# The routing of the next head in three pieces, between single pairs of rows

**Profiler page.** The page is one execution under the profiler, slowest core; times in us unless marked ns, Lnnn a source line. Parts: engine busy times, 40 slices in busy tenths (PEclk is TensorE's granted clock), DMA queues, the critical chain, the costliest instruction groups (busy, mean ns, idle before and its releaser), DMA issues.

```text
span 1948.1 us, 18739 instructions
## 1 busy us (share of the span) xinstructions
PE 1573.2 (81%) x4844; PEld 896.2 (46%) x4844; DVE 1389.6 (71%) x3352; ACT 413.4 (21%) x817; POOL 796.5 (41%) x618
## 2 busy tenths in 40 slices
PE   5989999987888895888888887776766777767787
PEld 4867888783444452444445443332222233323332
DVE  4179944347888768777777787776776777777777
ACT  3333333322444211111111111111111111111111
POOL 2432444414333645554444443343433344443342
PEclk9999999988999997999989997888888888888889
DMA  3221322379989886999999999998989899999998
GB/s 116 88 75 65 97 88 96 123 268 375 375 327 355 334 341 248 366 372 372 382 374 385 384 384 403 373 386 340 387 358 380 351 382 383 373 384 386 368 386 344
DMA packets 94141, 602.63 MB, mean 309 GB/s; under 512 B 10352, under 2 KB 12784, under 8 KB 28528
## 3 DMA queue, kind: packets, MB, share of 16 engines
q0 software_dynamic: 73728, 536.90, 68.8%
q1 hardware_dynamic: 20336, 64.88, 9.5%
HBM read 599.65 MB, written 2.10 MB: 309 GB/s over the span
## 4 chain that ended last, share of the span: by engine, by line
PE 31%; DVE 27%; issue 25%; POOL 7%; DMA 6%; ACT 3%; DVEq 1%; POOLq 0%; SPq 0%
PE banks L729 26%; DVE arena L1408 10%; POOL w_lo L1003 5%; DMA arena<-in_uv,eidx 5%; DVE ireg L1417 3%; POOL arena L1060 2%; ACT kiT L972 1%; PE banks L661 1%; DVE tokmaj L1408 1%; DVE maskreg L1408 1%; PE banks L490 1%; PE banks L491 1%; PE banks L492 1%; DVE ireg L1377 1%; DVE kiT L1380 1%
## 5 line engine op out<-in xcount | busy, mean ns | idle before, releaser
L729 PE MATMUL banks<-arena,ireg 128*128 128x512 f32 x2048 | 1017.0, 655 | 312.4 <-DVE ireg L1417 312.3
L1060 POOL DMA_INDIRECT arena<-in_uv,eidx x512 | 562.6, 1099 | 767.7 <-PE banks L729 631.1
L729 PEld LDWEIGHTS banks<-arena,ireg 128*128 128x128 f32 x2048 | 422.1, 211 | 878.9 <-issue 535.4
L1408 DVE CUSTOM_DVE_ANT_0 arena<-arena,tokmaj 128x1024 f32<-128x1024 f32 x288 | 341.1, 1220 | 18.0 <-issue 14.8
L972 ACT ACTIVATE kiT<-kiT 128x2 f32<-128x2 f32 (+1 forms) x258 | 52.5, 203 | 1110.5 <-DVE kiT L1408 1110.5
L1003 POOL TENSOR_TENSOR w_lo<-arena,w_hi 128x1024 fp32r<-128x1024 f32 x61 | 148.3, 2432 | 237.2 <-ACT w_hi L757 237.2
L1417 DVE TENSOR_SCALAR ireg<-cst,kiT 128x128 f32<-128x128 f32 x512 | 177.8, 405 | 93.3 <-ACT kiT L972 87.7
L1435 DVE TENSOR_TENSOR arena<-banks,arena 128x1024 f32<-128x1024 f32 x32 | 39.2, 1225 | 170.7 <-PE banks L729 170.7
L490 PE MATMUL banks<-x_hi,w_hi 128*128 128x512 f32 x328 | 128.8, 393 | 0.0
L492 PE MATMUL banks<-x_hi,w_lo 128*128 128x512 f32 x328 | 127.7, 389 | 0.0
L491 PE MATMUL banks<-xn_lo,w_hi 128*128 128x512 f32 x328 | 127.7, 389 | 0.0
(11 more groups left out here) (194 smaller groups left out, 1757.5 us busy)
## 6 DMA issues: line engine op xcount, KB each, us to landing
arena<-in_w_units SPq DMA_DIRECT2D x105, 512.0 KB, 3.4
arena<-in_uv,eidx POOLq DMA_INDIRECT x512, 9.4
arena<-in_x SPq DMA_DIRECT2D x4, 512.0 KB, 7.6
arena<-in_x SPq DMA_DIRECT2D x1, 2048.0 KB, 12.5
out_h<-arena SPq DMA_DIRECT2D x1, 1536.0 KB, 5.3
vreg<-in_keys_t SPq DMA_DIRECT2D x8, 128.0 KB, 9.2
arena<-in_rows SPq DMA_DIRECT2D x1, 512.0 KB, 13.3
kreg<-in_rows SPq DMA_DIRECT2D x1, 512.0 KB, 11.7
```

What stands on the lines that cost most here:

```text
L729: ins = pe.matmul(banks[:, 4 + 2 * pair + s, :], diag[:, k % DIAGS, :], slots[:, slot(k), D + s * 512:D + (s + 1) * 512], start=(k == 0), ...
L1060: pool.indirect_dma_start(slots[:, slot(k), :], None, uv, bass.IndirectOffsetOnAxis(eidx[:, i % 2, k:k + 1], 0)).then_inc(row_in[slot(k)], 16)
L1408: dve.tensor_tensor_reduce(out=dotjunk(i, k), in0=slots[:, slot(k), 0:D], in1=token, scale=1.0, scalar=0.0, op0=ALU.mult, op1=ALU.add, acc ...
```

**Old kernel.**

| | us |
|---|---|
| median of the timed runs | 1946.96 |
| the profiled execution's own time | 1949.94 |
| its span | 1948.1 |
| TensorE busy (matmul) | 1573.2 (81%) |
| VectorE busy | 1389.6 (71%) |
| ScalarE busy | 413.4 (21%) |
| GpSimd busy | 796.5 (41%) |
| DMA engines, mean share, 1200 to 1400 us | 0.93 |
| the 32 additions at the end of a head, first and last start | 490.8 and 1943.8 |
| idle time of VectorE ahead of these 32 additions | 170.7 |

**Task.**

```python
def block(xc):
    q = (xc @ peer_wq).reshape(TOKEN_BLOCK, PEER_HEADS, 2, PEER_HALF)
    s1 = jnp.einsum('thd,hnd->thn', q[:, :, 0], peer_k1)
    s2 = jnp.einsum('thd,hnd->thn', q[:, :, 1], peer_k2)
    v1, i1 = lax.top_k(s1, PEER_TOPK)
    v2, i2 = lax.top_k(s2, PEER_TOPK)
    cand = (v1[..., :, None] + v2[..., None, :]).reshape(TOKEN_BLOCK, PEER_HEADS, 256)
    cidx = (i1[..., :, None] * N_KEYS + i2[..., None, :]).reshape(TOKEN_BLOCK, PEER_HEADS, 256)
    top_s, pos = lax.top_k(cand, PEER_TOPK)
    eidx = jnp.take_along_axis(cidx, pos, axis=-1)
    g = jax.nn.softmax(top_s, axis=-1)
    ue, ve = peer_u[eidx], peer_v[eidx]
    act = jax.nn.gelu(jnp.einsum('td,thkd->thk', xc, ue), approximate=False)
    return jnp.einsum('thk,thkd->td', g * act, ve)
```

**Change tried.** Before, the rows of a head were handled four at a time (dots and diagonals of two pairs), with route_keys behind the second pair and route_pairs and route_experts together behind the fourth. After, the loop runs over single pairs: route_keys stands behind the first pair, route_pairs behind the second, route_experts behind the third. Side work stays behind every second pair. On ScalarE the exponential stands behind the second pair's GELU in place of the fourth's, ahead of that quarter's side work. The addition at the head's end is moved into a function of its own, unchanged. GELU still takes two dots at once, and single ones in the last four rows of the last head, as before.

```diff
--- before.py
+++ after.py
@@ -356,9 +356,9 @@
         ch_dve = sem("ch_dve")
 
         block = ctx.enter_context(nc.Block())
-        def gelu_groups(i, q):
-
-            return [[k] for k in range(4 * q, 4 * q + 4)] if i == ITERS - 1 and q == 3 else [[4 * q, 4 * q + 1], [4 * q + 2, 4 * q + 3]]
+        def gelu_groups(i, j):
+
+            return [[2 * j], [2 * j + 1]] if i == ITERS - 1 and j >= 6 else [[2 * j, 2 * j + 1]]
 
         def for_all_iterations(eng, body, enter=None, leave=None):
 
@@ -966,22 +966,24 @@
                 act.activation(sc.rearrange("p a n -> p (a n)"),
                                scores[:, (i + 1) * 2 * NKEY:(i + 2) * 2 * NKEY] if isinstance(r, int) else
                                scores[:, bass.ds((r + (i + 1)) * (2 * NKEY), 2 * NKEY)], ACT.Copy).then_inc(r_in, 1)
-                for q in range(4):
-                    for ks in gelu_groups(i, q):
+                for j in range(PTOP // 2):
+                    q = j // 2
+                    for n_gelu, ks in enumerate(gelu_groups(i, j)):
                         act.wait_ge(dot_done, r * PTOP + (i * PTOP + ks[-1] + 1))
                         act.activation(gel[:, ks[0]:ks[-1] + 1], dots[:, ks[0]:ks[-1] + 1], ACT.Gelu).then_inc(gel_done, 1)
-                    if q == 1:
+                    if j == 1:
                         act.wait_ge(r_max, r + (i + 2))
                         act.activation(gprob[:, (i + 1) % 2, :], best, ACT.Exp, bias=gstat[:, 0:1],
                                        accum_out=gstat[:, 1:2]).then_inc(r_exp, 1)
-                    if i < I_QUERY:
-                        side(4 * i + q)
-                    elif i < I_QUERY + PH:
-                        h = i - I_QUERY
-                        if q in (1, 2):
-                            side_query_out(r, h, q - 1)
-                        if q in (0, 1):
-                            split_weights2(r, U_QUERY2 + q, wq2_in[q], h)
+                    if j % 2 == 1:
+                        if i < I_QUERY:
+                            side(4 * i + q)
+                        elif i < I_QUERY + PH:
+                            h = i - I_QUERY
+                            if q in (1, 2):
+                                side_query_out(r, h, q - 1)
+                            if q in (0, 1):
+                                split_weights2(r, U_QUERY2 + q, wq2_in[q], h)
 
             for_all_iterations(act, experts)
 
@@ -1394,12 +1396,21 @@
                 first_scores_out(n)
             ROUTE_LINKS = 11 + 6 + 10
 
+            def add_sum(r, i):
+
+                dve.wait_ge(row_free, r * PTOP + (PTOP * (i + 1) + RING))
+                pair = i % 2 if i >= I_QUERY else 0
+                blk = resid[:, i // PH, :].rearrange("p (h c) -> p h c", h=2)
+                dve.wait_ge(acc_free, r + (i + 2))
+                dve.tensor_tensor(blk, banks[:, 4 + 2 * pair:6 + 2 * pair, :], blk, ALU.add).then_inc(acc_free, 1)
+
             def experts(r, i):
                 token = xn0 if i < PH else xn_tok[:, i // PH, :]
                 if i in (0, PH):
                     dve.wait_ge(xn_ready, NT if i else 1)
-                for q in range(4):
-                    for n_gelu, ks in enumerate(gelu_groups(i, q)):
+                for j in range(PTOP // 2):
+                    q = j // 2
+                    for n_gelu, ks in enumerate(gelu_groups(i, j)):
                         for k in ks:
                             n = i * PTOP + k
                             dve.wait_ge(row_in[slot(k)], r * 32 + 16 * (2 * i + k // RING + 1))
@@ -1408,31 +1419,29 @@
                             dve.tensor_tensor_reduce(out=dotjunk(i, k), in0=slots[:, slot(k), 0:D], in1=token,
                                                      scale=1.0, scalar=0.0, op0=ALU.mult, op1=ALU.add,
                                                      accum_out=dots[:, k:k + 1]).then_inc(dot_done, 1)
-                        dve.wait_ge(gel_done, r * 8 + (8 * i + 2 * q + n_gelu + 1))
-                        if q == 0 and n_gelu == 0:
+                        dve.wait_ge(gel_done, r * 8 + (8 * i + j + max(0, j - 6) * (i == ITERS - 1) + n_gelu + 1))
+                        if j == 0:
                             dve.wait_ge(r_done, r + (i + 1))
                         for k in ks:
                             n = i * PTOP + k
                             dve.wait_ge(row_free, r * PTOP + (n + 1 + RING - DIAGS))
                             dve.tensor_scalar(diag[:, k % DIAGS, :], ident, gel[:, k:k + 1], gprob[:, i % 2, k:k + 1],
                                               ALU.mult, ALU.mult).then_inc(diag_done, 1)
-                    if q == 0:
+                    if j == 0:
                         dve.wait_ge(r_in, r + (i + 2))
                         dve.nop(nofuse=True)
                         route_keys()
-                    if q == 1:
+                    if j == 1:
                         link.upto(link.count)
                         route_pairs()
+                    if j == 2:
                         route_experts((i + 1) % 2, r + (i + 2))
-                    if i < I_QUERY:
-                        side(4 * i + q)
-                    elif i < I_QUERY + PH and q >= 2:
-                        side_scores_out(r, i - I_QUERY, q - 2)
-                dve.wait_ge(row_free, r * PTOP + (PTOP * (i + 1) + RING))
-                pair = i % 2 if i >= I_QUERY else 0
-                blk = resid[:, i // PH, :].rearrange("p (h c) -> p h c", h=2)
-                dve.wait_ge(acc_free, r + (i + 2))
-                dve.tensor_tensor(blk, banks[:, 4 + 2 * pair:6 + 2 * pair, :], blk, ALU.add).then_inc(acc_free, 1)
+                    if j % 2 == 1:
+                        if i < I_QUERY:
+                            side(4 * i + q)
+                        elif i < I_QUERY + PH and q >= 2:
+                            side_scores_out(r, i - I_QUERY, q - 2)
+                add_sum(r, i)
 
             for_all_iterations(dve, experts, lambda rr: link.enter(rr, 2 * ROUTE_LINKS), link.leave)
 
```

**Predicted.** A chain through VectorE, TensorE and ScalarE was taken to set the late heads' pace. The terms summed as 1947 - 21 + 24 + 18 = 1968 us; half the net gave 1958 us, range 1926 to 1986.

**After the run.** New time over old: 1.0126, so slower.

The changed kernel takes 1974.21 us (median of 4 runs, 1966.41 to 1981.75) beside 1947.51 us of the kernel before (4 runs, 1946.84 to 1956.15): a ratio of 1.0126, 95% interval 1.0077 to 1.0176. It is slower, by 1.3%, and the interval lies clear of 1. The profiled execution took 1972.58 us, its span is 1970.8 us.

A forecast was written before the change was run, and what follows sets the result against it.

The forecast's parts named there:

- the halving of the net: Whole kernel: since waits overlap and TensorE may hide part, half of the net was taken, 1958 us instead of 1968.
- the late heads: 18 heads without side work: TensorE's final run starts 3.3 us earlier; gain 1.2 us each, 21 us.
- the query heads: 8 heads: weight split moves behind the routing's maximum, to about 14 us; 3 us more DMA idle each, 24 us.
- the attention term: 6 attention heads: the third pair's diagonals and the pieces behind them come later; about 3 us a head, 18 us lost.
- The case against it: Clock holds in every late head (36 us gained), one quarter's slack absorbs side work: 1920 us; chance of faster 0.27.
- GpSimd waits for that split before it issues the gather of row 8: Query heads: the later split holds this gather, where DMA share already dips to 0.80; 3 us a head.
- The shift of ScalarE's work: Attention heads: ScalarE's side work moves between the exponential and the third pair's GELU; about 3 us a head.

The follow-up runs named there:

- the fastest kernel: The changed kernel with both weight splits early and route_experts behind the fourth pair in heads 6 to 13: 1917.33 us, 0.9866 of before.

**Why the prediction was right on the whole and wrong in its parts.**

**The main cause.** The change makes the kernel slower because each of the eight query heads takes 51.7 us instead of 47.0, 38.2 us in all, against 15.2 us gained in the eighteen heads without side work. Two parts of the new order lengthen a query head, and each is enough by itself. First, ScalarE's weight splits fall behind an exponential that waits for the routing; GpSimd, which subtracts with that weight ahead of the next gathers, idles 13.95 us instead of 6.49, TensorE waits 4.33 us for the same weight, and in the head that was read the DMA engines stand still for a whole window of 4 us (share 0.00). Second, the last piece of the routing, route_experts, stands ahead of the fourth pair of rows, so TensorE gets rows 6 and 7 late, and the query product queued behind row 7 no longer runs while VectorE routes but inside the head's last run. In the changed kernel itself the first part hides the second: TensorE is so late from its wait for the weight that it runs rows 4 to 7 in one piece. With the weights early it is route_experts that it waits for (4.09 us ahead of row 6), and row 7 is done 31.5 us into the head in both. With only the splits taken out of the way the kernel took 1.0114 of before, with only route_experts put back behind the fourth pair 1.0105, and with both 0.9866, all beside 1.0126 of the change. In the last of these the splits stand earlier than they did before the change, and a query head takes 45.5 us in place of 47.0. That the early splits make this difference is likely but not shown: the exact old places of both splits were not run with route_experts behind the fourth pair.

**The direction and the total** were forecast: 1958 us, range 1926 to 1986, and 1974.21 came. The full sum of the terms was 1968 us, and the halving of the net, argued from overlapping waits, took 10 us away from it. That the total came near is in part luck. The terms were a gain of 21 us in the late heads and losses of 24 in the query heads and 18 in the attention heads; the trace shows a gain of 15.2, a loss of 38.2, and in the attention heads from 1 to 5 a gain of 1.9 us. Two errors of 14 and about 18 us cancel for the most part, and without the attention term, which did not come, the other two as forecast give a net loss of only 3 us, no direction at all. The case against it, with 36 us gained in the late heads and no loss beside, was put at 1920 us, outside the stated range; from 1947 it is 1911.

**The late heads** were to gain 1.2 us each, 21 us, as the last run of TensorE starts a pair earlier and may keep its clock. With the new order in heads 14 to 31 alone the kernel took 1929.31 us, 0.9916 of before: 16 us (interval 11 to 21). The mechanism was right: TensorE idles 3.20 us ahead of that run, where it idled 6.26, its granted clock is 1.00 (2.4 GHz) in the window of 4 us around its start, where it was 0.50 (1.2 GHz), and 32 matmuls take 14.00 us, where 31 took 15.28. The Trainium skill, TensorE: Matmul & The Clock Gate, section "What's actually happening", puts it as "the default state is throttled, and activity releases the throttle", and the runs agree as far as they go. Its size was somewhat too large, 0.8 us a head in the trace: in the head that was read row by row a gather that lands late breaks the run for 1.20 us.

**The query heads** were to lose 3 us each, because the split moves from about 4 to 8 us of the head to about 14, and holds the gather of row 8. The place was right to half a microsecond (14.5 us), the hold was there (GpSimd idles 13.95 us ahead of its subtraction in place of 6.49), and with the first split alone moved behind the exponential in the kernel before, where that brings it 21 us into the head, the kernel took 2037.68 us instead of 1947.8. Two things were missed. The loss is 4.8 us, not 3. And the step "GpSimd waits for that split before it issues the gather of row 8" was taken for the one reason. With these gathers issued ahead of the subtraction the time stayed at 1.0124 of before: TensorE waits for the weight as well, and done with row 7 only 31.6 us into the head in place of 23.8, it frees the slots of rows 4 to 7 late. And with both splits ahead of everything that waits for the routing the time stayed at 1.0114, with row 7 done 31.5 us into the head. The prediction asked what route_experts, one pair earlier, does to the late heads, and not what it does to rows 6 and 7 of the query heads and to the product that stands behind them in TensorE's queue: with route_experts put back behind the fourth pair as well, the kernel took 0.9866 of before and a query head 5.1 us less.

**The attention heads** were to lose 3 us each, 18 us. Heads 1 to 5 took 276.9 us after and 278.8 before: no loss. The other five traced kernels with the new order there show 275.4 to 276.9 us, the two others with the old order 279.1 and 279.3. The shift of ScalarE's work that the prediction named is in the trace. In the kernel after:

```profile
721.45 0.31 ACT L976 ACTIVATE kiT<-kiT,gstat 128x16 f32<-128x16 f32 x1 [2.13 <-DVE gstat L1366]
...
723.32 1.06 ACT L771 ACTIVATE arena<-arena 128x1024 f32<-128x1024 f32 x1 [1.47 <-DVE arena L1279]
...
728.14 0.20 ACT L973 ACTIVATE kiT<-kiT 128x2 f32<-128x2 f32 x1
```

The third pair's GELU comes at 728.14, 20.0 us into the head, where it came 15.8 us into it before (721.20 - 705.45). What failed is the step from there to the length of the head: heads 1 to 3 lost 5 us together and heads 4 and 5 gained 7. Why the last two gain was not tried by a run; VectorE's idle time ahead of the addition of head 4 fell from 12.9 to 7.8 us. What stays open is only how these heads balance; that they do not carry the loss is shown.

**What to carry to other kernels.**

When a wait is moved forward in an engine's stream, go through everything that now stands behind it on that engine and did not before, and follow each to who waits for it: here an exponential of 0.31 us was moved ahead of a weight split of 1.04 us, and the split gated GpSimd's gathers and a product. When one routing piece is moved to fill a gap of one engine, look at what the other engines had put into the old gap: TensorE's second query product had its place there. And where undoing the suspected part changes nothing, do not drop it before its partner has been undone too: here two causes each held the head near 51 us, each reversal alone moved the ratio by 0.001 to 0.002, within the noise, and both together by 0.026.

**What the runs showed of the hardware.**

VectorE and GpSimd slow each other down. A dot product that takes 1.22 us nearly everywhere takes 3.36 us where it starts under GpSimd's subtraction. VectorE and GpSimd in the kernel with early splits and route_experts behind the fourth pair:

```profile
1056.06 1.22 DVE L1419 CUSTOM_DVE_ANT_0 maskreg<-arena,tokmaj 128x1024 f32<-128x1024 f32 x1
...
1057.20 3.36 DVE L1419 CUSTOM_DVE_ANT_0 tokmaj<-arena,tokmaj 128x1024 f32<-128x1024 f32 x1
```

```profile
1056.45 3.04 POOL L1073 TENSOR_TENSOR wq_lo<-arena,wq_hi 128x1024 fp32r<-128x1024 f32 x1 [1.59 <-ACT wq_hi L919]
```

The Trainium skill, GPSIMD Engine Reference, section "1. Specifications", lists the SBUF interfaces as shared with VectorE, with contention where a VectorE instruction has two SBUF inputs; the dot product has two, and the trace agrees with 2.14 us more for it. The subtraction itself took 2354 ns in the median before and 2818 ns after the change, so where such instructions fall beside each other is one more thing that a new order moves: before the change none of the 16 subtractions met a dot product, after it all 16 did. In these rows the later of the two is longer by about what is left of the earlier: the dot by 2.14 us, with 2.29 us of the subtraction left, and the subtraction by 0.69 us over its 2.35, with 0.83 us of the dot before it left.

The issue of a gather on GpSimd shows the same. It takes 0.94 us alone; in the kernel after, from 700 us on, it took about 1.9 us where it began some 0.2 us behind the start of a dot, 1.6 us at 0.4, 1.5 us at 0.6 and 1.2 us at 0.8 (medians of 12 to 47 issues).

In windows of 4 us a DMA share of about 1.00 went with some 400 to 430 GB/s. In the query heads of the fastest kernel the share was 0.98 (390 GB/s over 364 us), so by this trace 2% of their time, about 7 us, is what idle DMA engines still cost there; this is an estimate from that one row.
